# Two-layer diffusion trunk on eight cores: sum of squares of the post-norms gathered during projection evacuation, warm-up matmuls left out

**Trace summary.** How to read it: one execution, slowest core, us unless ns; L and a number is a source line. 1 busy time by engine, 2 the same in 40 slices (tenths; PEclk the granted TensorE clock), 3 DMA queues, 4 the chain that set the end, 5 groups by cost and what they waited for, 6 DMA issues and landing times.

```text
span 1870.6 us, 22685 instructions; the slowest of 8 cores (1838.8 to 1870.6 us)
## 1 busy us (share of the span) xinstructions
PE 1546.8 (83%) x7972; PEld 725.9 (39%) x7972; DVE 502.2 (27%) x854; ACT 690.0 (37%) x1235; POOL 190.1 (10%) x210
## 2 busy tenths in 40 slices
PE   0796875789999787998899999789785899787766
PEld 0344651334444333443344444233221344255544
DVE  0312334342210421224321200643213410352201
ACT  1423347541111352775511113543445411455201
POOL 1000000001111010000011011000000022200121
PEclk9997886889999988558999999899887899899878
DMA  9665460135657585451355668734000499952999
GB/s 190 87 106 119 68 91 0 24 45 68 87 51 77 83 87 113 69 91 23 45 68 72 72 65 106 245 52 68 1 1 7 61 141 127 94 80 28 108 135 102
DMA packets 273198, 147.63 MB, mean 79 GB/s; under 512 B 115776, under 2 KB 262720, under 8 KB 273088
## 3 DMA queue, kind: packets, MB, share of 16 engines
q0 software_dynamic: 256992, 122.11, 53.7%
q1 hardware_dynamic: 16096, 24.07, 4.1%
HBM read 256.73 MB, written 11.53 MB: 143 GB/s over the span
## 4 chain that ended last, share of the span: by engine, by line
PE 70%; DMA 11%; ACT 8%; DVE 6%; issue 4%; SPq 1%; ACTq 0%; DVEq 0%; POOL 0%; POOLq 0%
PE ps L331 70%; DMA s_wb<-w_down 3%; DMA s_wb<-w_gu 2%; DMA s_wb<-modw 2%; ACT s_sqr L307 2%; DVE s_tmp L321 2%; ACT s_tmp L307 2%; DVE s_xT L311 2%; ACT s_hT L307 1%; DMA k0T<-s_stg 1%; DVE s_tmp L311 1%; DMA v<-s_stg 1%; ACT s_rstd L307 1%; DMA s_ropeEs<-ropeEs 1%; DMA s_M<-xsa 1%
## 5 line engine op out<-in xcount | busy, mean ns | idle before, releaser
L331 PE MATMUL ps<-s_hT,s_wb 128*128 128x512 bf16 (+2 forms) x3264 | 666.2, 366 | 30.7 <-DMA s_wb<-w_gu 21.2
L331 PEld LDWEIGHTS ps<-s_hT,s_wb 128*128 128x128 bf16 x3264 | 321.0, 100 | 371.1 <-issue 42.6
L307 ACT ACTIVATE s_tmp<-ps 128x512 f32<-128x512 f32 (+1 forms) x211 | 118.4, 562 | 466.2 <-PE ps L331 459.9
L331 PE MATMUL ps<-s_big,s_wb 128*128 128x512 bf16 (+1 forms) x1056 | 222.3, 375 | 23.8 <-DMA s_wb<-w_down 23.8
L331 PE MATMUL ps<-s_sqr,s_ones 128*128 128x512 bf16 (+2 forms) x240 | 99.9, 453 | 115.3 <-ACT s_sqr L307 106.4
L321 DVE SCALAR_TENSOR_TENSOR s_tmp<-s_M,s_mpar,s_rstd 128x512 f32<-128x512 f32 (+1 forms) x112 | 78.1, 708 | 398.2 <-ACT s_rstd L307 398.2
L311 DVE TENSOR_TENSOR s_big<-s_tmp,ps 128x512 bf16<-128x512 f32 (+1 forms) x132 | 84.9, 643 | 368.9 <-PE ps L331 368.8
L331 PE MATMUL ps<-s_mask1t,s_ones 128*128 128x512 bf16 x660 | 170.2, 421 | 0.0
L331 PEld LDWEIGHTS ps<-s_big,s_wb 128*128 128x128 bf16 x1056 | 106.9, 102 | 138.7 <-issue 31.6
L119 POOL DMA_DIRECT2D s_wb<-w_gu x88 | 76.9, 878 | 779.1 <-PE ps L331 776.2
L307 ACT ACTIVATE s_pbig<-ps 128x512 bf16<-128x512 f32 x224 | 124.7, 596 | 81.1 <-PE ps L331 80.1
(11 more groups left out here) (72 smaller groups left out, 895.7 us busy)
## 6 DMA issues: line engine op xcount, KB each, us to landing
s_wb<-w_gu POOLq DMA_DIRECT2D x88, 512.0 KB, 8.2
s_wb<-modw POOLq DMA_DIRECT2D x24, 1024.0 KB, 8.6
s_wb<-w_down POOLq DMA_DIRECT2D x32, 704.0 KB, 8.2
s_wb<-w_out POOLq DMA_DIRECT2D x8, 1024.0 KB, 9.1
s_wb<-w_in POOLq DMA_DIRECT2D x6, 1024.0 KB, 9.5
s_xT<-xp SPq DMA_DIRECT2D x2, 2048.0 KB, 30.6
s_wb<-w_in POOLq DMA_DIRECT2D x8, 512.0 KB, 12.9
s_wb<-w_qkv POOLq DMA_DIRECT2D x4, 1024.0 KB, 16.8
```

The lines of the kernel that those rows point to most:

```text
L307: S.op("act", lambda e, o=out, i=in_, f=func, s=scale, b=bias: e.activation(out=o, in_=i, func=f, bias=b, scale=s), reads, writes)
L331: S.op("pe", lambda e, o=out, l=lhsT, r=rhs, st=start, sp=stop: e.matmul(o, l, r, start=st, stop=sp), reads, writes, inc=True)
```

**Old kernel.**

- time, median of 3: 1867.35 us
- the profiled execution: its own time: 1872.18 us
- its span: 1870.6 us
- TensorE (PE) busy: 1546.8 us, 83%
- ScalarE (ACT) busy: 690.0 us, 37%
- VectorE (DVE) busy: 502.2 us, 27%
- granted TensorE clock, mean of the core shown: 0.884

**Computes.**

```
def rms_norm(x, g):
    y = x * rsqrt(mean(x * x, axis=-1) + EPS)
    return y * g

def trunk_layer(x, cond, layer, common, mix, ctx_kv):
    mod_w, mod_b, norm_g, w_gu, w_down = common
    m = silu(cond) @ mod_w + mod_b
    sh1, sc1, g1, sh2, sc2, g2 = split(m, 6)
    h = rms_norm(x, norm_g[0]) * (1 + sc1) + sh1
    mixed = mixer_conv_diff(h, ...) if layer % 2 == 0 else mixer_window_gqa(h, ...)
    x = x + g1 * rms_norm(mixed, norm_g[1])
    h = rms_norm(x, norm_g[2]) * (1 + sc2) + sh2
    gate, up = split(h @ w_gu, 2)
    f = (silu(gate) * up) @ w_down
    x = x + g2 * rms_norm(f, norm_g[3])
    return x
```

**Change tried.** A new class `EvacStats` squares each projection chunk on ScalarE straight from PSUM, right after the copy that evacuates it, and adds it up by a matmul with ones that is issued one chunk later. Two PSUM banks (6 and 7) hold the sums of the two groups, and the projection's own results go round six banks in place of eight. `postnorm` takes the finished sum in place of squaring `M` itself. This holds for all twelve post-norms: after the output projections and after the feed-forward layers. Pre-norms still square `xT`. The number of warm-up matmuls is set from 20 and 30 to 0 and 0.

```diff
--- before.py
+++ after.py
@@ -533,7 +533,7 @@
             MM(bk.ap[:, 0:W], ones_t[:, :], s.ap[:, 0:W], i == 0, i == n - 1, [s.buf, constb2], [bk.buf], inc=(i == n - 1))
         return bk
 
-    NWARM = [int(x) for x in os.environ.get("MK_WARM", "20,30").split(",")]
+    NWARM = [int(x) for x in os.environ.get("MK_WARM", "0,0").split(",")]
 
     def warm(n):
         if n <= 0:
@@ -554,9 +554,28 @@
             ACT(flat(hT, c)[:, d0:d0 + W], t.ap[:, 0:W], AF.Identity, [t.buf, parbuf(l, nB)], colbufs(hTb, c, d0, d0 + W),
                 bias=par(l, nB, c, ci))
 
-    def postnorm(l, ci, nG, g, m0, W, x0, eps):
+    class EvacStats:
+        def __init__(self, gs, banks_):
+            self.bank = {g: b for g, b in zip(gs, banks_)}
+            self.pend = None
+
+        def add(self, bk, c, g, W):
+            sq = sq_ring()
+            ACT(sq.ap[:, 0:W], bk.ap[:, 0:W], AF.Square, [bk.buf], [sq.buf])
+            self.flush()
+            self.pend = (sq, c, g, W)
+
+        def flush(self):
+            if self.pend is None:
+                return
+            sq, c, g, W = self.pend
+            sb_ = self.bank[g]
+            MM(sb_.ap[:, 0:W], ones_t[:, :], sq.ap[:, 0:W], c == 0, c == 7, [sq.buf, constb2], [sb_.buf], inc=True)
+            self.pend = None
+
+    def postnorm(l, ci, nG, g, m0, W, x0, eps, stat=None):
         srcs = [(M[:, c, g, m0:m0 + W], [Mb[c][g]]) for c in range(8)]
-        bk = sumsq(srcs, W)
+        bk = stat if stat is not None else sumsq(srcs, W)
         warm(NWARM[1])
         r = rstd_from(bk.ap[:, 0:W], bk.buf, W, 1024.0, eps)
         for c in range(8):
@@ -571,6 +590,8 @@
             b1 = next_piece(tagfmt % (l, 1), hold=1)
             vs = [wview(b0, 8, 512), wview(b1, 8, 512)]
             bis = [b0, b1]
+            set_rr(range(6))
+            es = EvacStats([g for (g, s0, W) in groups], [bank(6), bank(7)])
             for (g, s0, W) in groups:
                 for c in range(8):
                     v, bi, cc = vs[c // 4], bis[c // 4], c % 4
@@ -578,9 +599,14 @@
                     items = [(v[:, k, cc * 128:(cc + 1) * 128], src_t[:, k, g, s0:s0 + W], [wbb[bi], src_b[k][g]]) for k in range(8)]
                     mm_group(bk.ap[:, 0:W], bk.buf, items)
                     ACT(M[:, c, g, 0:W], bk.ap[:, 0:W], AF.Copy, [bk.buf], [Mb[c][g]])
+                    es.add(bk, c, g, W)
+                es.flush()
                 if after_group is not None:
-                    after_group(g)
+                    after_group(g, es.bank[g])
+            set_rr(range(8))
             return
+        set_rr(range(6))
+        es = EvacStats([g for (g, s0, W) in groups], [bank(6), bank(7)])
         for c in range(8):
             if c % nchunks_per_piece == 0:
                 bi = next_piece(tagfmt % (l, c // nchunks_per_piece))
@@ -591,6 +617,10 @@
                 items = [(v[:, k, cc * 128:(cc + 1) * 128], src_t[:, k, g, s0:s0 + W], [wbb[bi], src_b[k][g]]) for k in range(8)]
                 mm_group(bk.ap[:, 0:W], bk.buf, items)
                 ACT(M[:, c, g, 0:W], bk.ap[:, 0:W], AF.Copy, [bk.buf], [Mb[c][g]])
+                es.add(bk, c, g, W)
+        es.flush()
+        set_rr(range(8))
+        return es
 
     def ffn(l, ci, groups, xoff):
         for i in range(11):
@@ -609,6 +639,8 @@
                     ACT(t.ap[:, 0:W], bg.ap[:, 0:W], AF.Silu, [bg.buf], [t.buf])
                     hv = big[:, j * 1024 + g * 512: j * 1024 + g * 512 + W]
                     TT(hv, t.ap[:, 0:W], bu.ap[:, 0:W], ALU.mult, [t.buf, bu.buf], [hidb[j][g]])
+        set_rr(range(6))
+        es = EvacStats([g for (g, W) in groups], [bank(6), bank(7)])
         for c in range(8):
             bi = next_piece("dn%d_%d" % (l, c))
             v = wview(bi, JC, 128)
@@ -617,8 +649,11 @@
                 items = [(v[:, j, :], big[:, j * 1024 + g * 512: j * 1024 + g * 512 + W], [wbb[bi], hidb[j][g]]) for j in range(JC)]
                 mm_group(bk.ap[:, 0:W], bk.buf, items)
                 ACT(M[:, c, g, 0:W], bk.ap[:, 0:W], AF.Copy, [bk.buf], [Mb[c][g]])
+                es.add(bk, c, g, W)
+        es.flush()
+        set_rr(range(8))
         for (g, W) in groups:
-            postnorm(l, ci, 5, g, 0, W, xoff, EPS)
+            postnorm(l, ci, 5, g, 0, W, xoff, EPS, stat=es.bank[g])
 
     def exp_recip_mul(dst_ap, dst_bufs, v_ap, v_bufs, W):
         t = tmp_ring()
...
@@ -962,8 +997,8 @@
             for _ in mg:
                 pass
         set_rr(range(8))
-        def after_out(g):
-            postnorm(l, ci, 2, g, 0, 512, 0, EPS)
+        def after_out(g, stat):
+            postnorm(l, ci, 2, g, 0, 512, 0, EPS, stat=stat)
             prenorm(l, ci, 4, 3, xT, xTb, g * 512, 512, g * 512)
 
         proj_to_M("out%d_%d", l, 4, hT, hTb, [(0, 0, 512), (1, 0, 512)], after_group=after_out)
...
```

More of the change, by code:

```diff
@@ L1090, in sample_layer0 @@
         conv_ln_silu(0, 512)
-        proj_to_M("out%d_%d", l, 4, hT, hTb, [(0, 0, 512)])
-        postnorm(l, ci, 2, 0, 0, 512, 0, EPS)
+        es_ = proj_to_M("out%d_%d", l, 4, hT, hTb, [(0, 0, 512)])
+        postnorm(l, ci, 2, 0, 0, 512, 0, EPS, stat=es_.bank[0])
         prenorm(l, ci, 4, 3, xT, xTb, 0, 512, 0)
@@ L1194, in sample_layer1 @@
         ckpt("s1_attn")
-        proj_to_M("out%d_%d", l, 4, hT, hTb, [(0, 0, 256)])
-        postnorm(l, ci, 2, 0, 0, 256, 128, EPS)
+        es_ = proj_to_M("out%d_%d", l, 4, hT, hTb, [(0, 0, 256)])
+        postnorm(l, ci, 2, 0, 0, 256, 128, EPS, stat=es_.bank[0])
         ckpt("s1_out")
```

**Effect.** The edit saved 1.3% of the run time.

The changed kernel takes 1839.65 us (median of ten runs), where the one before takes 1866.94 us in the same series. The ratio is 0.9867, with a 95% interval of 0.9849 to 0.9885: 1.3% faster, 25 to 27 us. Some executions of either kernel are slower, with a lower granted clock on one half of the cores; the ratio leaves them out, the two medians do not. The forecast was 1813 us, 54 us faster. The direction held, the size was twice too large, and 1839.65 us lies just outside the range.

The account below looks back on a forecast made before the run. The prediction took what ends each norm's wait on TensorE as the bound, not TensorE's busy time. Squares 33, warm-ups 23 + 8 - 4 make 60 us, taken as 54: 1813 us, range 1797 to 1838.

Parts of the forecast that it names:

- 3.6 us for each of eight post-norms: Post-norms on the path at width 512: seven of eight squares move under matmuls, leaving one after the last chunk.
- the squares 33 us: Post-norm squares: 3.6 us at each of eight of width 512, about 2.2 us at two of 256; 33 us.
- 4.4 us coming back: Waits between groups: a pre-norm's 20 warm-ups delay the next projection's ready matmuls; about 4.4 us returns at each of two.
- the post-norms' 30 cost nothing by themselves: After post-norms: the 30 warm-ups (7.64 us) run beside the vector work that follows and delay nothing.
- 23 + 8 - 4 = 27: Warm-ups removed: 23 us where another group's matmuls are ready, 8 at first layer's end, 4 lost to cold starts.
- The first layer's end: The modw load, queued behind 60 warm-ups, stops ending the wait; VectorE's two post-norms become the limit; further 8 us back.
- 3.6 + 8: First layer's end: 3.6 us from a post-norm's squares, a further 8 us from the earlier modw load.
- The slow clock, the way named to the other side: TensorE starts without warm-ups: slow clock lasts far longer than 1.4 us, keeping gain under 2%; within 2% 0.17, slower 0.02.
- 1.4 us of slow clock at a start: Projection after a pre-norm: of 5.78 us of warm-ups, 1.4 us is slow clock that now falls on real matmuls.
- the rival: Some fifteen TensorE starts: slow clock costs 2 us more each, leaving about 1845 us; within 2% 0.17, slower 0.02.
- 60 us before 6 were taken off: Whole kernel: terms sum to 60 us; 54 taken, since some would be given back at DMA waits in the sample layers.

**Why the prediction was right in direction and twice too large.**

**The main cause: the squares' matmuls made TensorE wait for ScalarE in the middle of a projection.** The forecast said that seven of eight squares move under matmuls "where ScalarE has room", and took 3.6 us for each of eight post-norms. This is the step that failed: it took free time on ScalarE over the whole projection for free time at the moment when the matmuls need it, and left out the order of work on the two engines. TensorE runs its matmuls in program order, and the new one for chunk 0 stands after chunk 1's. When a projection follows a norm, ScalarE has no room just then: it spends 5.36 us writing the eight chunks of `hT` of the norm before (in layer 0's first group, it is still at the convolution's norm). So TensorE stopped for 5.11, 3.52 and 3.90 us at three of the four prompt projections, with ready matmuls queued behind. In layer 0 the first group's projection and post-norm took 28.6 us after the change where it had taken 23.1: 5.5 us slower where 3.6 faster was expected. In the kernel with the warm-ups alone left out no square's matmul stands among the projection's, and layer 0's two projections run through without a stop. With the squares' matmuls issued three chunks late in place of one, and nothing else changed, the first group's stage took 22.0 us, and the kernel 1828.04 us, ratio to the one before 0.9759 in place of 0.9867. About 20 of the 29 us that the forecast was short are this, most of it (16 us) in the three stages with a stall.

In whole times: the forecast gave the squares 33 us. On top of the kernel without warm-ups (0.9882) they brought 3 us as the change has them (0.9867), within the noise, and 23 us once their matmuls were issued later (0.9759).

The order of ScalarE's work was in the trace before: the `hT` operations of group 0 lie right over the start of group 1's projection, which began at 355.88 us:

```profile
352.84 5.36 ACT L307 ACTIVATE s_hT<-s_tmp,s_mpar 128x512 bf16<-128x512 f32 x8 [0.95 <-DVE s_tmp L321]
```

The rule of program order is also stated by the Trainium skill, "PSUM — Partial Sum Buffer", section "Engine vs sequencer instructions": matmuls start and complete in program order. The trace agrees: nothing runs on TensorE in the 3.52 us before the first square's matmul of layer 0's second group, though the projection's matmuls behind it are ready.

**Second: the moved matmuls are not free.** At the end of a projection the saving is what was forecast, or a little more. ScalarE's last copy out of PSUM and the logarithm of layer 0's first post-norm, before and after:

```profile
328.52 0.60 ACT L307 ACTIVATE s_M<-ps 128x512 f32<-128x512 f32 x1 [1.13 <-PE ps L331]
...
335.37 0.60 ACT L307 ACTIVATE s_tmp<-ps 128x512 f32<-128x512 f32 x1
```

```profile
333.45 0.60 ACT L307 ACTIVATE s_M<-ps 128x512 f32<-128x512 f32 x1 [0.86 <-PE ps L331]
...
336.43 0.60 ACT L307 ACTIVATE s_tmp<-ps 128x512 f32<-128x512 f32 x1
```

From one to the other it was 6.85 us and is 2.98, a saving of 3.9 where 3.6 were forecast. But part of it is paid back. The forecast noted that the number of operations is unchanged. Yet before, a post-norm's eight matmuls ran at ScalarE's pace while TensorE had nothing else to do; now they lengthen a stretch that TensorE bounds. Issuing only the first and last of each eight took 2.2 us off each prompt feed-forward stage and 0.6 or 0.7 us off each projection stage, 7 us over the prompt. It is most visible with two groups: both pay inline, while only the first group's squares had been on the path. So at the end of a feed-forward layer little is left of the 3.6 us: with the squares gathered at evacuation alone, that stage fell from 255.6 to 254.3 us.

**The warm-ups: right.** The forecast had 4.4 us coming back where the next group's matmuls are ready: with the warm-ups alone left out, the stages between two post-norms fell by about 4.5 us in each layer (40.2 to 35.6, 40.4 to 35.9) and the kernel by 1.2%, 22 us, where its terms for the warm-ups add up to 23 + 8 - 4 = 27. Also right was that the post-norms' 30 cost nothing by themselves, but for the first layer's end: with the pre-norms' 20 kept, leaving out the 30 gave no measurable gain (0.9921 against 0.9907, intervals overlap). What the forecast missed is that the two parts act against each other. The 20 warm-ups of the pre-norm covered the time in which ScalarE was away; once they are gone, the new matmuls wait for it. So of 4.5 us (no warm-ups) and 1.9 and 2.7 us (squares alone) in these two stages, 2.6 and 1.4 were left together.

**The first layer's end: right.** The forecast said that the load of the next layer's modulation weights (`modw`), held back behind 60 warm-ups, gives way there to VectorE's two post-norms as the limit. The next pre-norm starts 28.2 us after the last feed-forward matmul in place of 39.9, a gain of 11.7 us where 3.6 + 8 were forecast. The split between the two is not as forecast: from this layer's last post-norms to the next layer's first one, the squares alone brought 4.9 us (234.9 to 230.0) and the warm-ups alone 6.2 (to 228.7), both together 7.6. Either takes work out of the way of the load, and once VectorE is the limit more brings nothing.

**The slow clock, the way named to the other side: real, and about as large as the forecast allowed for.** The forecast counted 1.4 us of slow clock at a start; the rival had 2 us more at each of some fifteen. These are the page's rows for the matmuls on `hT`, before and with the warm-ups alone left out:

```profile
L331 PE MATMUL ps<-s_hT,s_wb 128*128 128x512 bf16 (+2 forms) x3264 | 666.2, 366 | 30.7 <-DMA s_wb<-w_gu 21.2
```

```profile
L331 PE MATMUL ps<-s_hT,s_wb 128*128 128x512 bf16 (+2 forms) x3264 | 690.2, 372 | 58.8 <-DMA s_wb<-w_gu 28.8
```

They took 24 us longer; 1.4 us at fifteen starts would be 21, the rival's 3.4 us at each 51. The kernel was 22 us faster all the same. That the changed kernel's 1839.65 us came close to the 1845 that the rival would have left is chance: the loss had another cause.

One place in detail. In the 14 us ahead of the feed-forward layer the granted clock fell from 0.86 to 0.51, as these two answers for the same stretch of one core show, before and after (stretch; busy us of PE, PEld, DVE, ACT, POOL with counts; granted clock, DMA share, GB/s):

```profile
374.20:388.00 13.80, 9.14 (x36) 3.47 (x35) 10.92 (x16) 5.41 (x9) 0.00 (x0) 0.86 0.16 22
```

```profile
375.50:389.60 14.10, 5.48 (x11) 1.38 (x12) 10.91 (x16) 5.65 (x10) 0.00 (x0) 0.51 0.53 70
```

A clock of 0.51 is nearly all at the lower level, 1.2 GHz; before, the warm-ups had brought it to 2.4 for most of the stretch. Yet the layer's 704 matmuls on `hT` took 154.6 us in place of 152.1: 2.5 us more, while the stage as a whole, with the warm-ups alone left out, was 3.0 us shorter (255.6 to 252.6). There the slow start costs less than the warm-ups that avoid it. The price of one matmul at the two levels is given by the Trainium skill, "TensorE: Matmul & The Clock Gate", section "Wait — 56ns, not 53.3ns?": 426.7 and 215.7 ns from start to start for 512 columns. The traces agree: 0.427 us between weight loads right after a stall, and 13.98 us for 64 matmuls, 0.218 each, at the warm clock.

**What stays open.** The forecast's sum was 60 us before 6 were taken off, 35 above the 25 measured. The stalls account for 20 of these, the inline matmuls for 7, and 5 are what the warm-ups' terms had too much: 32 together. As the parts act on each other, the balance was not drawn more closely. The sample layers' last 400 us vary by up to 17 us from core to core within one kernel, more than any part of the change is worth there, so what the change brings in them was not separated.

**What to carry to other kernels.**

Before placing a small matmul inside a stream that bounds the kernel, ask when its input is ready in the producer's own program order, not whether the producer is idle on average; one such wait stops every matmul behind it. Issue it several chunks late, as far as the ring of buffers allows: here a lag of three chunks in place of one nearly doubled the gain (1.3 to 2.4%). Warm-up matmuls cost most of their time where real matmuls are ready behind them (here 4.4 of 5.78 us), and may at the same time hide another wait, so try removals alone and together.

**What the runs showed of the hardware that was not expected.**

A stall of 3 to 5 us in the middle of dense matmuls can be paid twice. In the changed kernel, after the 5.11 us stall in layer 0's first group the granted clock was 0.50, and the next eight matmuls took 3.62 us; eight at the warm clock take 1.89. After the 3.52 us stall in the second group there was no such price: the granted clock was 1.00 over the 5.6 us behind it. All eight cores show the same at these two places. At the third, layer 1's second group, they differ, and not by the length of the stall: after 3.17 and 3.19 us the next eight took 3.62 us on two cores, after 3.58 and 3.64 us they took 1.89 on two others, and after 3.90 to 3.98 us 2.98 to 3.56 on the other four. So the length alone does not decide it; what does was not tried.
